# Two chunks of a pair five tiles apart, weights loaded chunk by chunk, embedding chunks between the last FFN down chunks

### Which function is being tuned?

```python
h = rmsnorm(x, g_mix)
z = h @ w_in + b_in                  # 1024 -> 8208, split into three branches and their gates
merged = sigmoid(ga)*(ya @ w_oa) + sigmoid(gm)*(ym @ w_om) + sigmoid(gc)*yc
x = x + merged @ w_o                 # "wo"
h2 = rmsnorm(x, g_ffn)
ua, ub = split(h2 @ w_up)            # 1024 -> 2 x 2816, "ua", "ub"
x = x + (silu(causal_dwconv3(ua) + b_fconv) * ub) @ w_down          # "down"
gate = sigmoid(rmsnorm(x, g_ple) @ w_ple_gate)                      # "pg"
x = x + gate * (pe @ w_ple)          # "emb": pe has 256 columns
y = rmsnorm(x, g_final)
```

### What does the change do?

- `pair_by_tile` no longer runs a tile of both chunks together: the second chunk of the pair is five tiles behind the first (LEAD = 5), and the waits for the second chunk's split weights and for its PSUM stand where it starts. In the first pair, ACT splits chunk 1 after activation tile 2, not before tile 0.
- `mean_square(1)` stands after turn 6 of the pair at JF (before: after tile 3); `mean_square(2)` after turn 6 of the pair at JP (before: ahead of job JP-2), with its square root and reciprocal moved to match.
- "wo", "down", "emb" and "pg" weights, before fetched two chunks in one DMA, come chunk by chunk like all others.
- The last part of "down" and the "emb" jobs alternate (before: four "emb", eight "down", four "emb").
- ACT computes one small square root at its start, ahead of the first wait for x.

```diff
--- before.py
+++ after.py
@@ -77,28 +77,14 @@
     for t in range(t0 + (2 if part else 0), min(t1 + 2, FT)):
         JOBS += [("ua", t), ("ub", t)]
     if part == 2:
-        JOBS += [("emb", i) for i in range(KD // 2)]
-    JOBS += [("down", KD * part + i) for i in range(KD)]
-JOBS += [("emb", i) for i in range(KD // 2, KD)]
+        for i in range(KD):
+            JOBS += [("down", KD * part + i), ("emb", i)]
+    else:
+        JOBS += [("down", KD * part + i) for i in range(KD)]
 JP = len(JOBS)
 JOBS += [("pg", i) for i in range(KD)]
 NJ = len(JOBS)
 AT_JOB = {job: c for c, job in enumerate(JOBS)}
-
-
-def paired(c):
-
-    c -= c % 2
-    return JOBS[c][0] in ("wo", "down", "emb", "pg") and JOBS[c][0] == JOBS[c + 1][0] and JOBS[c][1] + 1 == JOBS[c + 1][1]
-
-
-
-LANDS, _counts = [], [0] * 4
-for _c in range(NJ):
-    _s = (_c - _c % 2 if paired(_c) else _c) % 4
-    if _c % 2 == 0 or not paired(_c):
-        _counts[_s] += 16
-    LANDS.append((_s, _counts[_s]))
 
 
 def depth(c):
@@ -123,6 +109,7 @@
     n_steps += k
 PROMPT0 = 4
 RING = 5
+LEAD = 5
 SAMPLE0 = 41
 MEM0 = 76
 XT0 = 119
@@ -480,14 +467,11 @@
                 return rows_of(d["w_up"][0])[:, :, col:col + n]
 
             def load(c):
-                if not paired(c):
-                    if c >= 4:
-                        sp.wait_ge(gemm_done, c - 3)
-                    sp.dma_start(of_chunk(raw, c), weights(c, P)).then_inc(w_landed[c % 4], 16)
+                if c >= 4:
+                    sp.wait_ge(gemm_done, c - 3)
+                sp.dma_start(of_chunk(raw, c), weights(c, P)).then_inc(w_landed[c % 4], 16)
                 if c >= 4:
                     sp.wait_ge(gemm_done, c - 2)
-                if paired(c) and c % 2 == 0:
-                    sp.dma_start(raw[:, c // 2 % 2, 0:depth(c), :], weights(c, 2 * P)).then_inc(w_landed[c % 4], 16)
 
             page = []
 
@@ -753,6 +737,7 @@
             act.dma_start(cst[:, 0:P], d["cst"][:, 0:P]).then_inc(ident_in, 16)
             act.dma_start(gmix[:], d["g_mix"][0].rearrange("(p k) -> p k", p=P)).then_inc(gmix_in, 16)
             act.wait_ge(consts_ready, 4)
+            act.activation(dev[:, 0:1], eps_c[:], ACT.Sqrt)
             for b in range(TB):
 
                 rows = TS if b == QB else P
@@ -777,7 +762,7 @@
 
                 if c < NJ:
                     kt = depth(c)
-                    act.wait_ge(w_landed[LANDS[c][0]], LANDS[c][1])
+                    act.wait_ge(w_landed[c % 4], 16 * (c // 4 + 1))
                     if c >= 2:
                         act.wait_ge(gemm_done, c - 1)
                     act.activation(w_hi[:, c % 2, 0:kt, :], of_chunk(raw, c), ACT.Copy).then_inc(hi_ready, 1)
@@ -973,7 +958,6 @@
                     act.activation(c_out[:], psum[0:18, 4, :], ACT.Copy).then_inc(clast_copied, 1)
 
             hi(0)
-            hi(1)
             act.wait_ge(gmix_in, 16)
             for k in range(KD):
                 s = 4 + 2 * (k % 2)
@@ -981,6 +965,8 @@
                 act.wait_ge(xt_done, k + 1)
                 act.activation(a_hi[:, k, 0:TP], psum[:, s, :], ACT.Copy, scale=gain)
                 act.activation(a_hi[:, k, TP:T], psum[:, s + 1, 0:TS], ACT.Copy, scale=gain).then_inc(ahi_ready, 1)
+                if k == 2:
+                    hi(1)
             act.wait_ge(gates_in, 96)
             act.activation(ws_hi[:], ws[:], ACT.Copy).then_inc(wshi_ready, 1)
             for c in range(NJ):
@@ -1016,7 +1002,7 @@
                 if c == JF - 1:
                     act.wait_ge(outs, 16 * (2 * TB + 7))
                     deviation(1)
-                if c == JP - 3:
+                if c == JP - 1:
                     deviation(2)
                 if c == JF + 3:
                     for k in range(PT):
@@ -1104,13 +1090,18 @@
             def pair_by_tile(c, arrived, each, then=None, order=tuple(range(KD))):
 
                 xhi, xlo = operands(c)
-                for e in range(2):
-                    pe.wait_ge(lo_ready, c + e + 1)
-                    if c:
-                        evicted(pe, c + e - 2)
-                for n, k in enumerate(order):
-                    pe.wait_ge(arrived, each(n))
+                for turn in range(KD + LEAD):
                     for e in range(2):
+                        n = turn - LEAD * e
+                        if not 0 <= n < KD:
+                            continue
+                        k = order[n]
+                        if n == 0:
+                            pe.wait_ge(lo_ready, c + e + 1)
+                            if c:
+                                evicted(pe, c + e - 2)
+                        if e == 0:
+                            pe.wait_ge(arrived, each(n))
                         for a in range(2):
                             dst, cols = acc((c + e) % 2)[:, a, :], slice(a * HALF, (a + 1) * HALF)
                             pe.matmul(dst, w_hi[:, (c + e) % 2, k, :], xhi[:, k, cols], start=(n == 0), stop=False)
@@ -1118,8 +1109,8 @@
                             last = pe.matmul(dst, of_chunk(w_lo, c + e)[:, k, :], xhi[:, k, cols], start=False, stop=(n == KD - 1))
                         if n == KD - 1:
                             last.then_inc(gemm_done, 1)
-                    if then:
-                        then(n)
+                    if then and turn < KD:
+                        then(turn)
 
             def tokens(n):
                 if n == 0:
@@ -1423,7 +1414,7 @@
                     for t in range(FT):
                         last = pe.transpose(psum[:, 4, 16 * t:16 * t + 16], f_rows[:, t * P:(t + 1) * P], ident[0:16, 0:16])
                     last.then_inc(fcols_done, 1)
-                    pair_by_tile(c_, a_ready, lambda k: KD + k + 1, lambda k: mean_square(1) if k == 3 else None)
+                    pair_by_tile(c_, a_ready, lambda n: KD + n + 1, lambda n: mean_square(1) if n == 6 else None)
                     pe.wait_ge(std_ready, TB + 1)
                     pe.wait_ge(fconv_done, 1)
                     for k in range(PT):
@@ -1431,10 +1422,8 @@
                             pe.transpose(psum[:, 4 + k, b * P:(b + 1) * P], p_rows[:, b, k * P:(k + 1) * P], ident)
                         pe.transpose(psum[:, 6 + k, 0:TS], p_rows[0:TS, QB, k * P:(k + 1) * P], ident[0:TS, 0:TS]).then_inc(p_done, 1)
                 elif c_ == JP:
-                    pair_by_tile(c_, a_ready, lambda k: 2 * KD + k + 1)
+                    pair_by_tile(c_, a_ready, lambda n: 2 * KD + n + 1, lambda n: mean_square(2) if n == 6 else None)
                 elif c_ not in (JWO + 1, JF + 1, JP + 1):
-                    if c_ == JP - 2:
-                        mean_square(2)
                     half(c_, 0)
                     if len(steps) == 2:
                         step(steps[0])
@@ -1859,7 +1848,7 @@
                         dve.wait_ge(phi_ready, k + 1)
                         dve.tensor_tensor(p_lo[:, k, 0:TP], psum[:, 4 + k, :], p_hi[:, k, 0:TP].bitcast(F32), ALU.subtract)
                         dve.tensor_tensor(p_lo[:, k, TP:T], psum[:, 6 + k, 0:TS], p_hi[:, k, TP:T].bitcast(F32), ALU.subtract).then_inc(p_ready, 1)
-                if c_ == JP - 5:
+                if c_ == JP - 2:
                     scales(2)
 
             dve.wait_ge(std_ready, TB + 3)
```

### Where does the old version spend its time?

One profiled execution on the slowest core, in us unless ns is written; L12 is line 12 of the kernel. 1 busy time (PEld: TensorE's weight loads), 2 busy tenths in 40 slices (PEclk: granted clock), 3 DMA queues, 4 the chain that ended last, 5 costly groups with the idle time before them and its releaser, 6 DMA issues.

```text
span 1351.4 us, 21786 instructions
## 1 busy us (share of the span) xinstructions
PE 1264.5 (94%) x9137; PEld 1187.3 (88%) x9137; DVE 591.2 (44%) x916; ACT 405.2 (30%) x648; POOL 540.1 (40%) x315
## 2 busy tenths in 40 slices
PE   3999798997999999999989899999999999999896
PEld 3999797896788889887979899999999999999786
DVE  2200456510100132773652454877417871464276
ACT  4333343332233324324222243222112121124332
POOL 5332554552222222422333273555435454446330
PEclk9999999998999999999989999999999999999898
DMA  7579833365777618355456242222233222212212
GB/s 170 49 84 131 143 50 46 48 87 138 146 158 160 124 34 133 54 58 117 79 57 138 70 118 63 79 82 84 70 95 93 79 79 92 81 54 80 71 63 76
DMA packets 175239, 122.70 MB, mean 91 GB/s; under 512 B 10396, under 2 KB 163300, under 8 KB 174468
## 3 DMA queue, kind: packets, MB, share of 16 engines
q1 hardware_dynamic: 174070, 120.03, 43.6%
q0 software_dynamic: 784, 1.22, 0.4%
q10 hardware_dynamic: 288, 0.07, 0.0%
HBM read 113.91 MB, written 7.39 MB: 90 GB/s over the span
## 4 chain that ended last, share of the span: by engine, by line
PE 81%; DVE 7%; DMA 5%; ACT 2%; issue 2%; SPq 1%; POOL 1%; DVEq 0%; ACTq 0%; POOLq 0%
PE psum L1095 21%; PE psum L1096 21%; PE psum L1100 21%; DMA raw<-in_w_in 4%; PE psum L1116 1%; PE psum L1202 1%; PE psum L1211 1%; PE psum L1117 1%; PE psum L1118 1%; POOL w_lo L639 1%; DVE sq L1493 1%; PE psum L1251 1%; PE psum L1157 1%; ACT w_hi L783 1%; PE psum L1169 1%
## 5 line engine op out<-in xcount | busy, mean ns | idle before, releaser
L639 POOL TENSOR_TENSOR w_lo<-raw,w_hi 128x1024 fp32r<-128x1024 f32 (+3 forms) x180 | 401.9, 2234 | 670.9 <-ACT w_hi L783 670.5
L1095 PE MATMUL psum<-a_hi,w_hi 128*128 128x288 f32 x1760 | 493.4, 305 | 6.2 <-ACT w_hi L783 2.6
L1096 PE MATMUL psum<-a_lo,w_hi 128*128 128x288 f32 x1760 | 482.3, 299 | 0.0
L1095 PEld LDWEIGHTS psum<-a_hi,w_hi 128*128 128x128 f32 x1760 | 338.1, 192 | 14.5 <-issue 10.2
L1096 PEld LDWEIGHTS psum<-a_lo,w_hi 128*128 128x128 f32 x1760 | 338.2, 192 | 1.6 <-issue 1.2
L783 ACT ACTIVATE w_hi<-raw 128x1024 fp32r<-128x1024 f32 (+3 forms) x180 | 173.1, 962 | 543.0 <-PE psum L1100 397.0
L1100 PE MATMUL psum<-a_hi,w_lo 128*128 128x288 f32 x1760 | 270.1, 295 | 0.1
L1100 PEld LDWEIGHTS psum<-a_hi,w_lo 128*128 128x128 f32 x1760 | 246.9, 189 | 0.3 <-POOL w_lo L639 0.3
L1095 PE MATMUL psum<-hid_hi,w_hi 128*128 128x288 f32 x352 | 94.9, 296 | 2.2 <-ACT w_hi L783 2.2
L1096 PE MATMUL psum<-hid_lo,w_hi 128*128 128x288 f32 x352 | 94.7, 295 | 0.0
L1785 DVE TENSOR_TENSOR xT<-psum,xT 128x576 f32<-128x576 f32 x32 | 24.2, 757 | 124.5 <-PE psum L1100 113.1
(11 more groups left out here) (408 smaller groups left out, 1796.9 us busy)
## 6 DMA issues: line engine op xcount, KB each, us to landing
raw<-in_w_in SPq DMA_DIRECT2D x64, 512.0 KB, 8.7
raw<-in_w_up SPq DMA_DIRECT2D x44, 512.0 KB, 3.8
kp<-in_cache_k SPq DMA_DIRECT2D x32, 256.0 KB, 4.5
vp<-in_cache_v SPq DMA_DIRECT2D x32, 256.0 KB, 4.0
raw<-in_w_down SPq DMA_DIRECT2D x8, 1024.0 KB, 5.1
xs<-in_x_prompt SPq DMA_DIRECT2D x8, 512.0 KB, 8.5
raw<-in_w_o SPq DMA_DIRECT2D x4, 1024.0 KB, 5.1
raw<-in_w_ple_gate SPq DMA_DIRECT2D x4, 1024.0 KB, 5.1
```

Source lines behind the costliest of these rows:

```text
L639: pool.tensor_tensor(of_chunk(w_lo, c), of_chunk(raw, c), w_hi[:, c % 2, 0:kt, :].bitcast(F32), ALU.subtract).then_inc(lo_ready, 1)
L1095: pe.matmul(dst, w_hi[:, slot, k, :], xhi[:, at_tile[k], cols], start=(k == 0), stop=False)
L1096: pe.matmul(dst, w_hi[:, slot, k, :], xlo[:, at_tile[k], cols], start=False, stop=False)
```

### What were the times without the change?

| what | value |
|---|---|
| time, median of 3 | 1352.56 us |
| the profiled execution: time, span | 1353.25 us, 1351.4 us |
| PE busy | 1264.5 us (94%) |
| mean granted TensorE clock, share of full | 0.978 |
| PE 850 to 1205 us (most of the FFN up and down) | 355.00 of 355.00 us busy, clock 1.00 |
| PE 1260 to 1290 us (before and in the first "pg" pair) | 23.17 of 30.00 us busy, clock 0.89 |
| PE 1290 to 1351 us (the rest of "pg" and the end) | 47.32 of 61.00 us busy, clock 0.92 |
| eight matmuls of L1100 on the chain of waits | 1.07 us |
| split of a chunk: ACT w_hi (L783), POOL w_lo (L639), mean | 962 ns, 2234 ns |
| landing of a 512 KB chunk of w_up, of a 1024 KB pair of w_down | 3.8 us, 5.1 us |

### What was predicted before the run?

PE was taken to bound the kernel, idle at the head of all four pairs for the second chunk's split. Terms 4.5 + 3.8 + 4.7 + 0.3 + 9.7 = 23 us gave 1330 us, 8 in 10 between 1323 and 1340.

### Did it help?

The kernel now needs 1.7% less time.

The changed kernel takes 1331.0 us, the median of 6 runs (1326.36 to 1333.23), against 1353.14 us for the kernel before beside it (6 runs, 1350.06 to 1358.27). The ratio is 0.9833, with a 95% interval of 0.9813 to 0.9853: 22.1 us less. The profiled execution took 1326.36 us, with a span of 1324.5 us.

What follows compares the result with a forecast made beforehand.

Steps and rivals of the forecast that it cites:

- The sum, 23 us and 1330 us: Whole kernel: 4.5 + 3.8 + 4.7 + 0.3 + 9.7 = 23 us gained, so 1330 us.
- Start, 4.5 us forecast: First pair: PE starts near 18 instead of 23.93 us, some given back in the first turns; 4.5 us gained.
- the pace of transposing, ACT and DVE: First turns after the start: they run at this pace, about 2 us each, which gives some of the gain back.
- "wo", 3.8 us forecast: Head of the "wo" pair: PE's wait for one ACT split and 2.69 us of POOL goes; 3.8 us gained.
- "ua", 4.7 us forecast: "ua" pair: 3.8 us gap and slow clock go; PE passes the mean square about 4.7 us earlier; 4.7 us gained.
- Last "down" part, 0.3 us forecast: Last "down" jobs: 2.8 us of DMA starvation goes, but a new wait of about 2.5 us comes; 0.3 in the sum.
- waits about 2.5 us for its hidden tile: First "down" job, now straight behind the last "ub": it waits about 2.5 us for its hidden tile.
- "pg", 9.7 us forecast: "pg" pair: PE's wait falls to about 2 us; first result goes on about 9.7 us earlier, carried to the end.
- PE stood from 1260.4 to 1271.5: Head of "pg" before the change: PE idle for a 5.07 us DMA, an ACT split and two POOL splits of 4.65 us.
- The way to no gain that was named: 512 KB loads late in "wo", "down", "pg": 0.6 us wait in each of 40 chunks costs 24 us, about 1354 us.

### Why was the prediction right, and which terms were not?

The sum, 23 us and 1330 us, was met (22.1 us and 1331.0 us), and its main cause is shown: PE no longer waits at the head of a pair for the split of the second chunk's weights. With the two chunks of a pair run together again, all else of the change kept, the kernel took 1353.81 us, 0.9989 of the kernel before. With the stagger kept and order and loads put back, it took 1333.71 us, 0.9836 of it, against 0.9833 for the whole change. So the stagger carries the gain, and the alternation and the chunk-wise loads together bring nothing net that the intervals (0.4% each way) would show. In the experiment without the stagger the places of the mean squares and of ACT's split of chunk 1 were put back with it, so "the stagger" stands for all three. The early square root was in both kernels and was not tested by itself; without the stagger it brought nothing.

**Start, 4.5 us forecast, 4.4 us by the traces.** PE starts at 17.73 in place of 23.93 us and gives 1.8 us back. The forecast put that on the pace of transposing, ACT and DVE. In the trace PE waits for DVE's tiles 0.7 us in all (0.2 before); most of the rest are two groups of transposes that now fall into the stretch of slow matmuls at the start and take 1.29 and 1.23 us there, against 0.79 us later. With only this part undone the kernel ended 3.8 us later.

**"wo", 3.8 us forecast, 5.0 us by the traces.** The forecast was one ACT split and 2.69 us of POOL, and the idle time ahead of the pair was 3.69 us, as read. Left out was the wait behind the pair. Before, both chunks ended together, so the split for the next job could start only then; the timeline of PE in the kernel before shows a wait for the hi part and, between the next two rows, a stop of 0.27 us for the lo part (hi matmuls start 0.13 us apart, and the lo ones start 0.40 us after the last):

```profile
779.33 0.40 PE L1095 MATMUL psum<-mg_hi,w_hi 128*128 128x288 f32 x1 [0.41 <-ACT w_hi L783]
...
781.42 0.29 PE L1096 MATMUL psum<-mg_lo,w_hi 128*128 128x288 f32 x1
781.82 1.33 PE L1100 MATMUL psum<-mg_hi,w_lo 128*128 128x288 f32 x8
```

Five tiles apart, the first chunk ends five tiles' work before the second, and the next split is done in that time. By the distances between starts, 3.9 us went ahead of the pair and 1.0 us behind it. Busy time by stretch shows it (us, then PE, PEld, DVE, ACT and POOL busy, clock, DMA share, GB/s), the same 290 matmuls in the kernel before and in the changed one:

```profile
744.60:788.47 43.87, 39.67 (x290) 37.93 (x290) 22.03 (x22) 14.26 (x24) 18.08 (x10) 1.00 0.34 97
```

```profile
735.55:774.46 38.91, 38.91 (x290) 37.88 (x290) 24.16 (x22) 14.27 (x24) 17.52 (x10) 1.00 0.40 111
```

**"ua", 4.7 us forecast, 5.1 us by the traces.** The size was met, the way to it was not. The forecast let PE pass the mean square 4.7 us earlier and the chain behind it (square root, reciprocal, convolution) hand that on. The mean square starts at 830.25 us before and at 813.10 us after, 17.15 us earlier, of which 14.01 us had been gained already: 3.1 us, since one tile more of matmuls (0.8 us) now stands ahead of it. The chain then got 2.2 us shorter, because one small copy on it took 0.17 in place of 2.35 us, which was not forecast. Before, that copy starts 0.04 us behind the start of a POOL split (838.12 to 840.49 us) and ends with it; in the changed kernel the split had ended before it began. DVE's timeline, the kernel before, then the changed one:

```profile
838.16 2.35 DVE L1770 COPY f_last<-u_f 128x2 f32<-128x2 f32 x1
```

```profile
821.00 0.17 DVE L1759 COPY f_last<-u_f 128x2 f32<-128x2 f32 x1
```

So DVE's result came 5.3 us earlier and no longer holds PE up; what remains is PE's own time. What the PE timelines give for the 5.1 us: the wait of 2.38 us for the second split, 12 matmuls fewer in the first 4 us of the pair at the low clock (19 against 31, 0.133 us each, so 1.6 us), and the wait of 1.0 us for DVE's y_f at the end of the chain, 5.0 us together; none of the three is left. Busy time by stretch, first 4 us of the pair, in the kernel before and in the changed one:

```profile
822.10:826.10 4.00, 4.00 (x19) 4.00 (x20) 0.90 (x3) 0.00 (x0) 1.68 (x1) 0.57 0.00 0
```

```profile
805.60:809.60 4.00, 4.00 (x31) 3.97 (x31) 2.89 (x3) 1.03 (x2) 4.00 (x2) 1.00 0.43 125
```

**Last "down" part, 0.3 us forecast.** The 2.8 us of waits that were to go did go (0.6 and 2.2 us in the kernel before). The step that failed is that the first "down" job "waits about 2.5 us for its hidden tile". It waits 4.3 us. The three operations of DVE that need the last "ub" result take 2.0 us together, about the forecast. But DVE was late already: it begins them 2.1 us after the last "ub" job ended (1190.32 us), because its chain from the last "ua" result (convolution, a product on POOL, one on DVE), which starts when that job ends, was done only at 1192.4 us. Of this, 1.6 us is again the small copy (1.79 in place of 0.17 us) next to a POOL split (1184.98 to 1186.82 us). The chain of waits of the changed kernel:

```profile
1185.05 1.79 DVE f_last L1759
...
1189.64 1.42 POOL yr_f L731
1191.17 1.20 DVE y_f L1804
1192.39 0.77 DVE y_f L1806
1193.18 0.47 DVE hid_hi L1808
1193.67 0.77 DVE hid_lo L1809
1194.58 0.58 PE psum L1081
```

And the wait leaves PE at the low one of its two clock levels. Ten microseconds from the first "down" matmul on, in the changed kernel and in the same kernel run again:

```profile
1194.50:1204.50 10.00, 9.92 (x65) 9.95 (x66) 2.46 (x2) 3.00 (x5) 2.59 (x2) 0.85 0.18 52
```

```profile
1196.00:1206.00 10.00, 9.87 (x58) 9.90 (x59) 1.64 (x2) 2.58 (x5) 1.66 (x1) 0.75 0.12 36
```

and with the job order of before, where the first "down" job does not wait (the copy took 0.17 us there):

```profile
1195.90:1205.90 10.00, 10.00 (x76) 10.00 (x76) 2.61 (x3) 3.65 (x6) 6.10 (x4) 1.00 0.39 116
```

The alternation costs 11 and 18 matmuls in these 10 us, at 0.133 us 1.5 and 2.4 us, on top of the wait. This is why the order of before, with all else of the change, is faster: 1324.15 and 1328.24 us in two series, against 1331.0 and 1332.74 us for the change. From the last "ub" on it is 2.8 and 4.7 us faster in the traces, less than wait and slow matmuls together, in part since it has a further wait of 0.7 us and runs slowly for 3 us behind its wait at "pg". The Trainium skill, "TensorE: Matmul & The Clock Gate", "What's actually happening", says that the gate sets the clock by how busy PE has been recently, at half rate when idle; by that rule the wait is followed by slow matmuls, and the trace agrees here (starts 0.24 us apart behind the 4.26 us wait, 0.13 us elsewhere); not every wait is followed by them, as the last section shows.

**"pg", 9.7 us forecast.** The step that failed is "PE stood from 1260.4 to 1271.5". That was read off the chain of waits, which goes over to the weights' DMA at 1260.47 us because the DMA ended last; PE worked on. The timeline of PE in the kernel before shows the mean square (from 1261.09 us) and "emb" jobs up to 1265.5 us, a wait of 6.04 us, and a further wait for DVE inside the "pg" jobs:

```profile
1265.09 0.42 PE L1100 MATMUL psum<-p_hi,w_lo 128*128 128x288 f32 x2
1271.55 0.58 PE L1116 MATMUL psum<-a_hi,w_hi 128*128 128x288 f32 x1 [6.04 <-POOL w_lo L639]
...
1296.67 0.58 PE L1095 MATMUL psum<-a_hi,w_hi 128*128 128x288 f32 x1 [2.22 <-DVE gate_p L1826]
```

The wait left after the change was forecast as about 2 us and is 2.08 us. From the end of the last "ub" to the end of the span the kernel before took 142.0 us and the changed one 134.2 us, and 136.6 us in a second trace of it: 5.4 to 7.8 us gained where 10.0 us were forecast. The first "pg" result was to go on 9.7 us earlier (10.0 us with the "down" part); counted from the end of the last "ub", DVE takes it up 4.7 us earlier (1285.91 and 1262.12 us; 2.3 us in the second trace). What came on top was not forecast: the wait of 2.22 us, and the slow matmuls behind it (starts 0.24 us apart up to 1300.1 us, 1.6 us lost by an estimate from 14 matmuls at 0.133 us), are both gone. The chunk-wise loads are what shortened the "pg" wait: with the old order they leave 2.1 us at "pg" and none at the first "down" job, and the wide ones 4.3 us and 1.9 us; from the last "ub" on that is 6.4 us.

So "wo" and "ua" were sized too low by 1.6 us together and the last stage too high by 2.2 us or more, and the errors offset each other; that the sum came within 1 us is luck to that extent. The way to no gain that was named, narrow loads that come late, did not occur: the narrow loads landed in 4.0 to 4.1 us, and no wait for a DMA or for an ACT split stands in the "wo", "down" or "pg" jobs of the changed kernel.

### What carries over to other kernels?

When two accumulations share operands that arrive one by one, let the second trail the first by as much work as its own preparation takes: it hides that preparation at the head and also frees the next job's preparation at the tail. A chain of waits tells who ended last, and not when an engine became idle; read the length of a wait from the engine's own timeline. Before short jobs are moved away from behind a long chain on another engine, measure how long that chain runs: here they had covered a wait of 4.3 us, and putting them back made the changed kernel 4.5 us faster by the medians of one series and 6.9 us by another, with intervals that overlap slightly. Check also what runs beside such a chain: one small copy on it took 0.17 us by itself and up to 2.35 us next to a split on POOL.

### What did the runs show of the hardware?

- The clock behind a wait does not go by the length of that wait alone. After 3.69 us at "wo" in the kernel before, the matmuls ran at full clock (starts 0.13 us apart). After 4.26 us at "down" and 6.04 us at "pg" they ran at the low level. After a wait of 2.1 us at "pg", both happened in one and the same kernel: in the first trace of the changed kernel the clock stayed full, in the second it fell 0.8 us after PE had started again, and 38 in place of 49 matmuls started in 6.6 us (1.5 us at 0.133 us each). Among the five traces with this wait of 2.05 to 2.08 us the clock stayed full in one. So one trace does not show what a short wait costs. PE's busy time and clock from the restart on, first trace, then second, and the second's timeline:

```profile
1249.10:1255.70 6.60, 6.60 (x49) 6.60 (x50) 0.56 (x1) 1.50 (x2) 4.24 (x2) 1.00 0.22 66
```

```profile
1251.50:1258.10 6.60, 6.56 (x38) 6.56 (x39) 0.61 (x1) 1.55 (x2) 4.25 (x2) 0.74 0.23 67
```

```profile
1251.54 0.40 PE L1107 MATMUL psum<-a_hi,w_hi 128*128 128x288 f32 x1 [2.07 <-POOL w_lo L623]
...
1252.36 0.44 PE L1109 MATMUL psum<-a_hi,w_lo 128*128 128x288 f32 x1
```

- A small copy on DVE can take as long as the POOL operation beside it. The copy of 128x2 took 0.17 us in 21 of its 22 executions in the kernel before and 2.35 us in one, which began 0.04 us behind a POOL split and ended with it; in the changed kernel it was 1.79 us in one of 22, 0.07 us behind the start of a split of 1.84 us.
- One small square root ahead of the first wait left a single load of ACT's function table at the start (1.28 us, at 1.65 us), and the squares and roots of x that followed needed none; the kernel before had two behind the first landing of x. The Trainium skill, "ScalarE: Activation LUTs", "What ACT_TABLE_LOAD costs", gives about 1283 ns for the load, and the trace agrees; the 1.38 us of drain that it adds is not seen, as the next operation starts at 2.95 us, right behind. The last tile of x was scaled 2.1 us earlier for it (DVE at 12.72 against 14.82 us). How much of that reaches the end was not measured by itself: at 14.14 us ACT waited for the first weights.
- The unchanged stretch of some 700 us varied by 7 us between two traces of one kernel. What varies in it stays open; a single trace is too little to credit a change with time there.
